# Values in two chunks of 456 columns, with the forget columns and the last 112 value columns as one transposed unit

**Profile.** The page is one execution under the profiler, slowest core; times in us unless marked ns, Lnnn a source line. Parts: engine busy times, 40 slices in busy tenths (PEclk is TensorE's granted clock), DMA queues, the critical chain, the costliest instruction groups (busy, mean ns, idle before and its releaser), DMA issues.

```text
span 291.5 us, 4164 instructions; the slowest of 8 cores (288.5 to 291.5 us)
## 1 busy us (share of the span) xinstructions
PE 283.3 (97%) x1537; PEld 248.8 (85%) x1537; DVE 148.4 (51%) x315; ACT 156.5 (54%) x281; POOL 127.4 (44%) x77
## 2 busy tenths in 40 slices
PE   6999999999999999999999999999999999999794
PEld 6999999999999988888787887878787878887584
DVE  1764227206641168462455646564657555766583
ACT  3756586113610377572654645465665648778271
POOL 3000002920300324512957274459779785998100
PEclk9988888999998998898999999999999999999699
DMA  6999993264039228885050545226195604679202
GB/s 164 313 300 354 272 340 90 93 179 146 2 102 264 74 92 270 282 160 191 8 172 2 104 150 89 94 63 192 36 202 174 197 40 142 225 208 244 89 0 72
DMA packets 17572, 45.12 MB, mean 155 GB/s; under 512 B 2302, under 2 KB 3710, under 8 KB 17552
## 3 DMA queue, kind: packets, MB, share of 16 engines
q1 hardware_dynamic: 16816, 44.32, 51.5%
q10 hardware_dynamic: 432, 0.53, 0.8%
q0 software_dynamic: 304, 0.02, 0.1%
HBM read 44.25 MB, written 0.60 MB: 154 GB/s over the span
## 4 chain that ended last, share of the span: by engine, by line
PE 85%; DMA 7%; POOL 5%; DVE 1%; ACT 0%; issue 0%; ACTq 0%; DVEq 0%
PE ps L714 39%; PE ps L614 33%; PE ps L797 3%; DMA ql<-b_rows 3%; PE ps L737 2%; DMA lpcb<-scratch 2%; PE ps L764 2%; DMA v<-x_t 2%; PE ps L755 2%; POOL xh L566 2%; POOL xl L566 2%; PE ps L780 2%; PE ps L786 1%; POOL vs L598 1%; POOL lpcb L594 1%; PE ps L814 0%
## 5 line engine op out<-in xcount | busy, mean ns | idle before, releaser
L714 PE MATMUL ps<-xh,wsp 128*128 128x512 f32 x224 | 79.9, 408 | 0.0
L714 PEld LDWEIGHTS ps<-xh,wsp 128*128 128x128 f32 x224 | 42.5, 190 | 10.4 <-issue 2.6
L614 PE MATMUL ps<-wsp,xh 128*128 128x336 f32 (+2 forms) x192 | 43.2, 331 | 1.4 <-ACT xh L849 1.4
L714 PE MATMUL ps<-xl,wsp 128*128 128x512 f32 x112 | 43.8, 391 | 0.0
L614 PEld LDWEIGHTS ps<-wsp,xh 128*128 128x128 f32 x192 | 33.9, 199 | 1.9 <-issue 1.2
L614 PE MATMUL ps<-wsp,xl 128*128 128x336 f32 (+2 forms) x96 | 27.7, 330 | 0.0
L594 POOL TENSOR_TENSOR lpcb<-lpcb,mask_sb 128x1024 f32<-128x1024 f32 x8 | 19.1, 2393 | 14.1 <-DMA lpcb<-scratch 13.9
L714 PEld LDWEIGHTS ps<-xl,wsp 128*128 128x128 f32 x112 | 21.2, 189 | 3.0
L566 POOL TENSOR_TENSOR wsp<-wraw,wsp 128x1024 fp32r<-128x1024 f32 (+1 forms) x7 | 15.7, 2240 | 16.0 <-ACT wsp L836 16.0
L598 POOL TENSOR_TENSOR vs<-v,vs 128x512 fp32r<-128x512 f32 x16 | 20.6, 1297 | 3.6 <-ACT vs L952 3.6
L957 ACT ACTIVATE lpcb<-lpcb,nmax 128x512 f32<-128x512 f32 x16 | 11.4, 716 | 18.0 <-DVE nmax L1163 18.0
(11 more groups left out here) (208 smaller groups left out, 636.7 us busy)
## 6 DMA issues: line engine op xcount, KB each, us to landing
wraw<-w_units SPq DMA_DIRECT2D x28, 512.0 KB, 6.6
lpcb<-w_units SPq DMA_DIRECT2D x13, 512.0 KB, 6.0
lpcb<-x_n SPq DMA_DIRECT2D x8, 512.0 KB, 11.3
lpcb<-scratch SPq DMA_DIRECT2D x8, 512.0 KB, 7.1
v<-x_t SPq DMA_DIRECT2D x5, 512.0 KB, 12.1
lpcb<-scratch SPq DMA_DIRECT2D x16, 128.0 KB, 3.1
wraw<-w_units SPq DMA_DIRECT2D x4, 384.0 KB, 6.7
wraw<-w_units SPq DMA_DIRECT2D x4, 320.0 KB, 10.1
```

The source lines that it names most:

```text
L614: return mm(ps[:, t, 0:w], (xh, xl)[S_HALF[e]][:, k, t * P:(t + 1) * P], w_cols(u, M_HALF[e], slice(k % 2 * w, (k % 2 + 1) * w)), start=(k ...
L714: i = mm(into, lhs, rhs, start=(first and e == 0 and kind != "G"), stop=(last and e == MMS - 1))
```

**Timings so far.**

| what | value |
|---|---|
| median of 3 runs | 292.03 us |
| the profiled execution: its own time, its span | 293.31 us, 291.5 us |
| spans of the 8 cores | 288.5 to 291.5 us |
| TensorE matmul busy | 283.3 us (97%), 1537 instructions |
| TensorE weight load busy | 248.8 us (85%) |
| VectorE, ScalarE, GpSimd busy | 148.4, 156.5, 127.4 us |
| mean granted TensorE clock, slowest core | 0.949 |
| value matmuls (L614) | 576 in number, 5.8 to 103 us |
| in the chain of waits: 8 transposes of the forget columns (L671), 8 of the queries (L743) | 0.87 us, 1.05 us |

**Task.**

```python
h = rmsnorm(x, ln_pre)
proj = h @ w_in                       # q, k, v, z of 1024 columns each, fl of 16
log_f = log_sigmoid(fl + b_f)
cum = cumsum(log_f, axis=1)           # over tokens, one row for each head
s = q @ k.T * 64 ** -0.5 + cum[t] - cum[s]    # causal
o = softmax(s) @ v
y = (o * silu(z)) @ w_out
x = x + rmsnorm(y, ln_post)
x = x + (p @ ple_w_proj) * sigmoid(x @ ple_w_gate + ple_b_gate)
```

**Modification.** The values go in two chunks of 456 columns. The 16 forget columns and the last 112 value columns form one unit (`R`) between them: its 128 weight columns are stationary, and the tokens move, 512 at a time, into banks 0 and 1. VectorE scales the two banks by `rstd_b` into a new tile `rest`; the gates read rows 0 to 15 of it. Behind the first query group, TensorE turns `rest` back in eight transposes, and VectorE copies the value columns out. The read-back of rstd is issued ahead of the mask and the query weights.

```diff
-CHUNK_HEADS = (5, 5, 6)
-HEAD_AT = (0, 5, 10)
-CHUNKS = len(CHUNK_HEADS)
-CHUNK_W = [n * HD + (HEADS if c == 0 else 0) for c, n in enumerate(CHUNK_HEADS)]
-
-FIRST_COLS, LATER_COLS = slice(0, CHUNK_W[0]), slice(CHUNK_W[0], 2 * CHUNK_W[0])
+CHUNKS = 2
+REST_W = P - HEADS
+CHUNK_W = (D - REST_W) // CHUNKS
+REST_AT = CHUNKS * CHUNK_W
...
-UNITS = ([("V", c, i) for c in range(CHUNKS) for i in range(KK)]
+
+
+UNITS = ([("V", 0, i) for i in range(KK)] + [("R", 0, 0)] + [("V", 1, i) for i in range(KK)]
...
-SPLIT_AT = (["A", "B", "kt1", "pt", "vs"] * len(UNITS))[:FIRST_K]
+SPLIT_AT = (["pt", "vs", "A", "B", "kt1"] * len(UNITS))[:FIRST_K]
...
-    out += [("group", "Q", 0, k) for k in range(KT)] + [("q_drain", 0)]
+    out += [("group", "Q", 0, k) for k in range(KT)] + [("q_drain", 0), ("rest_turn",)]
...
-            for u in range(KK + 1, 2 * KK):
-                load_unit(u)
+            load_unit(SECOND)
             for t in range(STAGES, TT):
                 load_rows(t)
             sp.dma_start(xq_first[:], xq).then_inc(xq_in, 16)
             sp.dma_start(xq_raw[:].rearrange("p (k n) -> p k n", k=KT), xq_t).then_inc(xq_t_in, 16)
...
-            for u in range(2 * KK, FIRST_Q):
-                load_unit(u)
-            sp.dma_start(mask_sb[:], mask).then_inc(mask_in, 16)
-            for u in range(FIRST_Q, FIRST_Q + 3):
+            for u in range(SECOND + 1, FIRST_Q):
                 load_unit(u)
             sp.wait_ge(rstd_turned, 1)
             for b in range(P // 32):
...
             sp.wait_ge(rstd_out, 16 * (P // 32))
             sp.dma_start(rstd_b[:].rearrange("p (t n) -> p t n", t=TT),
                          rstd_row.rearrange("(o t) n -> o t n", o=1).to_broadcast([P, TT, P])).then_inc(rstd_in, 16)
+            sp.dma_start(mask_sb[:], mask).then_inc(mask_in, 16)
+            for u in range(FIRST_Q, FIRST_Q + 3):
+                load_unit(u)
...
+                        if k == 0 and t < 2:
+                            pe.wait_ge(rest_scaled, t + 1)
+                        elif k == 0:
+                            pe.wait_ge((v_used_act, v_used_dve)[t % 2], t // 2 + 1)
...
             for k in range(BY_PASS):
                 v_by_pass(k)
             v_chunk(0, range(TT))
-            v_chunk(1, range(TT))
-            pe.wait_ge(v_scaled, 2)
-            for used in (v_used_act, v_used_dve):
-                pe.wait_ge(used, TT // 2 + 1)
-            for t in range(TT):
-                m = turn(ps[0:HEADS, t // 4, t % 4 * P:(t % 4 + 1) * P], fl[:, t, :], ident[:])
-            m.then_inc(fl_turned, 1)
-            v_chunk(2, (*range(2, TT), 0, 1))
+            for h in range(2):
+                pe.wait_ge(*lo_done(REST))
+                pe.wait_ge((v_used_act, v_used_dve)[h], 1)
+                for k in range(KT):
+                    for e in range(MMS):
+                        m = mm(ps[:, h], w_cols(REST, S_HALF[e], slice(k * P, (k + 1) * P)), (xh, xl)[M_HALF[e]][:, k, half(h)],
+                               start=(k == 0 and e == 0), stop=(k == KT - 1 and e == MMS - 1))
+                m.then_inc(rest_ready, 1)
+            v_chunk(1, (*range(2, TT), 0, 1))
...
+                elif what == "rest_turn":
+                    pe.wait_ge(rest_scaled, 2)
+                    for used in (v_used_act, v_used_dve):
+                        pe.wait_ge(used, TT // 2 + 1)
+                    for t in range(TT):
+                        m = turn(ps[:, t // 4, t % 4 * P:(t % 4 + 1) * P], rest[:, t * P:(t + 1) * P], ident[:])
+                    m.then_inc(rest_turned, 1)
                 elif what == "q_turn":
                     pe.wait_ge(q_copied, 2)
+                    pe.wait_ge(rest_kept, 1)
...
-            split_hi(KK)
+            split_hi(REST)
...
-            for u in range(KK + 1, EARLY_END):
+            for u in (SECOND, SECOND + 1):
                 split_hi(u)
...
-                    for u in range(KK * (c + 1), KK * (c + 2)):
+                    act.wait_ge(col_dve, 6)
+                    for u in range(FIRST_Q, FIRST_Q + KK):
                         split_hi(u)
-                if c == 1:
-                    act.wait_ge(col_dve, 6)
-                at, w = HEAD_AT[c] * HD, CHUNK_HEADS[c] * HD
                 for t in range(0, TT, 2):
                     act.wait_ge(v_ready, c * TT + t + 1)
                     scale = col[:, 2, t:t + 1] if c else 1.0
-                    if c == 0:
-                        A(fl[:, t, :], ps[:, t, w:w + HEADS], ACT.Copy)
-                    A(v[:, t, at:at + w], ps[:, t, 0:w], ACT.Copy, scale=scale).then_inc(v_used_act, 1)
+                    A(v[:, t, at:at + CHUNK_W], ps[:, t, 0:CHUNK_W], ACT.Copy, scale=scale).then_inc(v_used_act, 1)
...
-                    for u in range(EARLY_END, 2 * KK):
-                        split_hi(u)
...
+                    for u in range(SECOND + 2, FIRST_Q):
+                        split_hi(u)
...
-            for u in range(KK, EARLY_END):
+            for u in (REST, SECOND, SECOND + 1):
                 split_lo(u)
 
             for c in range(CHUNKS):
-                at, w = HEAD_AT[c] * HD, CHUNK_HEADS[c] * HD
-                for u in range(KK * (c + 1), KK * (c + 2) if c else 0):
-                    split_lo(u)
-                if c == 1:
-
-                    dve.wait_ge(v_used_act, TT // 2)
-                    dve.wait_ge(v_used_dve, TT // 2)
-                    rstd = col[:, 2, 0:TT]
-                    v0 = v[:, :, 0:CHUNK_HEADS[0] * HD]
-                    tt(fl[:], fl[:], rstd[:, :, None].to_broadcast([P, TT, HEADS]), ALU.mult).then_inc(v_scaled, 1)
-                    tt(v0, v0, rstd[:, :, None].to_broadcast([P, TT, CHUNK_HEADS[0] * HD]), ALU.mult).then_inc(v_scaled, 1)
+                at = c * CHUNK_W
+                if c:
+                    for u in range(FIRST_Q, FIRST_Q + KK):
+                        split_lo(u)
                 for t in range(1, TT, 2):
                     dve.wait_ge(v_ready, c * TT + t + 1)
                     scale = col[:, 2, t:t + 1] if c else 1.0
-                    if c == 0:
-                        ts(fl[:, t, :], ps[:, t, w:w + HEADS], 1.0, None, ALU.mult)
-                    ts(v[:, t, at:at + w], ps[:, t, 0:w], scale, None, ALU.mult).then_inc(v_used_dve, 1)
+                    ts(v[:, t, at:at + CHUNK_W], ps[:, t, 0:CHUNK_W], scale, None, ALU.mult).then_inc(v_used_dve, 1)
                 if c == 0:
-                    for u in range(EARLY_END, 2 * KK):
-                        split_lo(u)
                     dve.wait_ge(xq_t_in, 16)
                     xq3 = xq_raw[:].rearrange("p (k n) -> p k n", k=KT)
                     tt(xq3, xq3, g_pre_sb[:, :, None].to_broadcast([P, KT, P]), ALU.mult).then_inc(xq_scaled, 1)
...
                     nc.vector.tensor_copy(rstd_sq[:, 0, 0:TT], col[:, 2, 0:TT]).then_inc(rstd_copied, 1)
                     dve.wait_ge(rstd_copied, 1)
                     nc.vector.transpose(rstd_sq[:, 1], rstd_sq[:, 0]).then_inc(rstd_turned, 1)
-                if c == 1:
+                    dve.wait_ge(v_used_act, TT // 2)
+                    dve.wait_ge(v_used_dve, TT // 2)
+                    v0 = v[:, :, 0:CHUNK_W]
+                    tt(v0, v0, col[:, 2, 0:TT][:, :, None].to_broadcast([P, TT, CHUNK_W]), ALU.mult).then_inc(v_scaled, 1)
+                    dve.wait_ge(rstd_in, 16)
+                    for h in range(2):
+                        dve.wait_ge(rest_ready, h + 1)
+                        tt(rest[:, half(h)], ps[:, h], rstd_b[:, half(h)], ALU.mult).then_inc(rest_scaled, 1)
                     w0, w1, w2, w3 = gate_work
                     dve.wait_ge(bf_in, 16)
-                    dve.wait_ge(fl_turned, 1)
-                    ts(w1, ps[0:HEADS, 0:2, :].rearrange("p b n -> p (b n)"), bf[:], None, ALU.add).then_inc(gate_dve, 1)
+                    dve.wait_ge(rest_scaled, 2)
+                    ts(w1, rest[0:HEADS], bf[:], None, ALU.add).then_inc(gate_dve, 1)
...
+                elif what == "rest_turn":
+                    dve.wait_ge(rest_turned, 1)
+                    for n in range(2):
+                        m = nc.vector.tensor_copy(v[:, 4 * n:4 * n + 4, REST_AT:D],
+                                                  ps[:, n].rearrange("p (t n) -> p t n", t=4)[:, :, HEADS:P])
+                    m.then_inc(rest_kept, 1)
...
-            at = HEAD_AT[n] * HD
-            w = wv[:, at:at + CHUNK_HEADS[n] * HD]
-            if n == 0:
-                w = np.concatenate([w, wf], axis=1)
-            part = w[2 * i * P:2 * (i + 1) * P]
+            part = wv[2 * i * P:2 * (i + 1) * P, n * CHUNK_W:(n + 1) * CHUNK_W]
+        elif kind == "R":
+            part = np.concatenate([wf, wv[:, REST_AT:]], axis=1)
```

More of the change, by code:

```diff
@@ L40 @@
 M_HALF = (0, 1, 0)
-CHUNK_HEADS = (5, 5, 6)
-HEAD_AT = (0, 5, 10)
-CHUNKS = len(CHUNK_HEADS)
-CHUNK_W = [n * HD + (HEADS if c == 0 else 0) for c, n in enumerate(CHUNK_HEADS)]
-FIRST_COLS, LATER_COLS = slice(0, CHUNK_W[0]), slice(CHUNK_W[0], 2 * CHUNK_W[0])
+CHUNKS = 2
```

(41 more changed lines are left out.)

**After the run.** Change in run time: +2.0%.

| | before | changed |
|---|---|---|
| median of 6 runs | 292.53 us | 298.32 us |
| ratio of undisturbed runs | 1 | 1.0199 (95% interval 1.0167 to 1.0231) |
| spans of the 8 cores in the profiled execution | 288.5 to 291.5 us | 291.8 to 297.1 us |
| matmuls, TensorE busy | 1537, 283.3 us | 1393, 283.0 us |

What follows compares the result with a forecast made beforehand. TensorE was taken to bound the kernel. Wait +4.6, fewer matmuls -1.1, start -0.7 and turning +0.2 summed to +3.0 us, taken as 2.2 us for an emptier queue: 294.2 us, range 290.6 to 297.6.

Steps and rivals of the forecast that it cites:

- TensorE bounds this stretch: Value matmuls, 7.40 to 103.26 us: only TensorE's own time, and waits the change puts into it, move the end.
- the new dependence: Second chunk's tiles 0 and 1 need two banks, freed only when the stationary unit's sums are scaled by rstd.
- The wait of 4.6 us: Before the second chunk's tiles 0 and 1: banks free 19.0 us after chunk 0, TensorE there after 14.4 us.
- The round trip of 8.3 us: rstd through memory: write at 64.7 us, broadcast issued at 68.7 us, quickest landing 4.3 us.
- the discount for an emptier queue: rstd's round trip meets an emptier queue, so 2.2 us was taken in place of the summed +3.0 us.
- The 1.1 us from 144 fewer matmuls: Value products: 432 matmuls in place of 576, same columns streamed, 8 ns each over the columns, 1.1 us given back.
- about 289 us: End time if rstd landed before TensorE gets to the two banks, with fewer matmuls also holding the clock up.
- The 0.7 us at the start: First value chunk gives each arriving token piece a third more work: estimated gain 0.7 us.
- The 0.2 us for turning the whole unit: Turning shaped like the queries' eight transposes (1.05 us) replaces the forget columns' (0.87 us): 0.2 us more.

**Why the direction was right and the size was wrong.**

The prediction was 294.2 us with a range of 290.6 to 297.6 us; the kernel took 298.32 us. Its chances put a change within 1% (0.50) ahead of the slowdown by over 1% that came (0.38). The main cause of the slowdown is that TensorE has to wait for rstd, written to memory and read back, before two PSUM banks come free: 6.8 us on the slowest core, and then 2.7 us more because the clock granted in and behind the wait is 0.50. With the two banks copied out before the round trip, and nothing else changed, the kernel took 0.9984 of the time before (0.9948 to 1.0019), on another chip, where the changed kernel took 294.1 us against 284.1 us before.

- **That TensorE bounds this stretch, and that the new dependence puts a wait into it: right.** The wait stands where it was forecast, in front of tile 0 of the second chunk.
- **The wait of 4.6 us: mis-sized, 6.8 us measured on the slowest core, 4.2 to 6.4 us on the others.** The prediction let rstd be turned 10.0 us after the first chunk, its row land 8.3 us later and the scaling take 0.7 us, 19.0 us in all, and TensorE arrive after 14.4 us. On the slowest core it was 22.2 us (TensorE done with the first chunk at 49.8 us, rstd turned at 62.8 us, the first bank free at 72.0 us), and TensorE arrived after 15.5 us. The step that failed most is the turning of rstd: 12.9 us there, 11.2 to 11.7 us on the others. Of that, 1.9 us is a copy of 8 elements that took 2.03 us instead of 0.17 us, because GpSimd's split of a weight unit ran beside it; with those splits moved behind the copy it took 0.17 us. The Trainium skill, SBUF — State Buffer, section "SBUF: two separate sides", says that VectorE, in its two-port modes or with two inputs in SBUF, and GpSimd share a pair of ports under an exclusive lock, held for a whole instruction; the trace agrees, as the copy ended when the first of the two 2.1 us splits did. The slowest core also drained the first chunk late: ScalarE and VectorE came to the drains only behind a weight unit that landed at 48.83 us. What that added to the 12.9 us was not measured by itself.
- **The round trip of 8.3 us: right, but the discount for an emptier queue was not.** It took 8.5 us on the slowest core (62.8 to 71.3 us) and 6.9 to 9.2 us on the others. The prediction cut its sum from 3.0 to 2.2 us because the round trip would meet an emptier queue. The write side did get shorter, 2.2 us where it had been 4.0, but the landing of the row took 6.3 us where it had been 4.3, and nothing was left of the gain.
- **The step that was missing: what the clock does behind a wait.** The sum took TensorE's rate as unchanged after it. Granted clock 0.50 (1.2 GHz) held until about 78 us, and the 174 matmuls left of the second chunk took 39.20 us; with 30 matmuls of zeros put into the wait, so that TensorE stayed busy, they took 36.5 us at 1.00. The Trainium skill, TensorE: Matmul & The Clock Gate, section "What's actually happening", says that the throttled state is the default and that activity releases it; the trace agrees, 0.50 behind the idle wait and 1.00 behind the filled one.
- **The 1.1 us from 144 fewer matmuls: not there.** The prediction divided a 10 us stretch by the 71 matmuls counted in it. That count includes those that its edges cut; VectorE drained every second tile, six matmuls, 0.88 us apart, so one took 147 ns and not 141. What a matmul took over its columns at 2.4 GHz was 13 ns, which would have made the gain 1.9 us, but it is 18 ns at 456 columns and 14 ns at the 512 of the new unit: 384 x 18 + 48 x 14 = 7.6 us against 576 x 13 = 7.5 us. Fewer, wider matmuls gave back nothing, and the kernel without the wait is as fast as before and no faster, where the prediction gave it about 289 us, 1% less than before.
- **The 0.7 us at the start: not seen in the end time.** The prediction expected this gain because the first chunk gives each arriving piece of the tokens more work. The kernel without the wait has that start too, and is level with the one before.
- **The 0.2 us for turning the whole unit: nothing.** The prediction took 1.05 us, as the queries' eight transposes had taken, but they had run at granted clock 0.81; the new eight took 0.87 us (at 116.75 us on the slowest core), as long as the forget columns' before.

The steps sum up on the slowest core (core 4): a wait of 6.8 us and 39.20 - 36.5 = 2.7 us at the low clock make 9.5 us. TensorE reached the queries at 111.28 us against 102.79 us on the same core before, 8.5 us later, and its span grew by 7.2 us:

```profile
102.79 17.79 PE ps L714 x72
```

The clock elsewhere blurs this sum. The kernel before was held at 0.81 from 40 to 50 us, at 0.94 from 80 to 100 us and at 0.91 from 100 to 120 us on that core, the changed one at 1.00 in all three apart from its wait; up to the queries that is worth about 3 us (an estimate from these clocks), while TensorE idled 1.5 us more in the first 60 us. Where the clock was 1.00 but for the wait and the stretch behind it, nothing was given back, and the same change cost 10.0 us (294.1 against 284.1 us on another chip, one run). So it is luck of the clock that the result's 5.8 us lie as near to the forecast 2.2 us as they do. Whether the idle time itself let the clock up later was not tried.

**What to carry to other kernels.**

Before a PSUM bank is made to wait for a value that travels through memory, copy the sums out raw and scale them later in SBUF; two copies of 0.63 us took away a loss of 3.5% (one run of the kernel with the wait). Price an idle wait of several microseconds on TensorE as the wait plus what the low clock behind it costs, here 1.4 to 2.8 us. Take the cost of one matmul from an unbroken run of matmuls with a known count, which does not begin behind a wait, and not from a count in a window, and do not carry what it takes over its columns from one width to another.

**What the hardware showed that was not expected.**

- What a matmul took over its columns, back to back at granted clock 1.00, was 13 ns at 320 and 384 moving columns, 18 ns at 456, and 14 ns at 512. It does not simply grow with the width; why 456 columns took more was not tried.
- The kernel before took 292.5 us beside the changed one, with stretches at granted clock 0.81, and 284.1 us on another chip at 1.00. The Trainium skill, TensorE: Matmul & The Clock Gate, section "Seeing it yourself", tells of a peak-current limiter that holds a whole die at 13/16 of the clock when several of its cores run dense matmuls; the granted 0.81 agrees with its size. It does not agree with when the limit comes: on that other chip all eight cores ran dense matmuls for 280 us at a mean granted clock of 0.99 to 1.00, in each of 17 executions.
- A copy of 8 elements for each partition took twelve times its time (2.03 against 0.17 us) because of a neighbour's instruction, and sat on the path.
